# Norm roots signalled after the power, a token's root moved into VectorE's head product, and the forget gates' logarithm awaited where it is used

### What does this kernel compute?

```python
def rms_norm_2(x, g):
    xf = x.astype(jnp.float32)
    y = xf * lax.rsqrt(jnp.mean(xf * xf, axis=-1, keepdims=True) + EPS)
    return (y * g.astype(jnp.float32)).astype(x.dtype)
...
        h = rms_norm_2(x, mix_norm)
        (fq, fk, fv, ff, dq, dk, dv, iq, ik, iw, ga, gb) = split_columns(h @ w_in)

        fq = rms_norm_2(fq.reshape(B, S, N_HEADS_FOX, HEAD_DIM), fox_q_norm)
        fk = rms_norm_2(fk.reshape(B, S, N_HEADS_FOX, HEAD_DIM), fox_k_norm)
        fv = fv.reshape(B, S, N_HEADS_FOX, HEAD_DIM)
        log_f = jax.nn.log_sigmoid((ff + b_forget).astype(jnp.float32))
        o_a = fox_attention(fq, fk, fv, log_f).reshape(B, S, FOX_W)
...
        merged = jax.nn.sigmoid(ga) * (o_a @ w_branch_a) + jax.nn.sigmoid(gb) * (o_b @ w_branch_b)
        x = x + merged @ w_out
```

### What was edited?

GpSimd's `measure` marks the norm's root as ready right after the power; the half root is computed only for the mixer stage, behind it, under a mark of its own that the first gate waits for; the third product is gone. The root per head is no longer multiplied on GpSimd by the token's root: VectorE's `head_norm` takes both factors in one operation. VectorE's `lf2` ends after it has handed the sum to ScalarE; the wait for the logarithm and the two operations behind it move to the head of `lf3`. Six assumed durations of the plan change with this.

```diff
-    "nT": [...], "measure": [("ACT", 1.2), ("DVE", 0.1), ("POOL", 2.2)],
+    "nT": [...], "measure": [("ACT", 1.2), ("DVE", 0.15), ("POOL", 1.0)],
...
-    "lf2": [("DVE", 0.3), ("ACT", 1.6)], "lf3": [("DVE", 0.3)],
+    "lf2": [("DVE", 0.2), ("ACT", 1.6)], "lf3": [("DVE", 1.3)],
...
-    "cumT": [...], "head_square": [("ACT", 0.69), ("DVE", 0.85), ("POOL", 2.9)],
+    "cumT": [...], "head_square": [("ACT", 0.69), ("DVE", 0.85), ("POOL", 2.3)],
...
             def gate_part(k, b):
...
+                if k == 0:
+                    e.wait_ge(roots.sem, roots.after(("r_half", b)))
...
                 e.tensor_scalar(u1, e1, 1.0, None, ALU.add).then_inc(dve_out.sem, dve_out.mark(("lf2", b)))
+
+            def lf3(b):
+                z, e1, u1 = lt[:, b, 0, :], lt[:, b, 1, :], lt[:, b, 2, :]
                 e.wait_ge(act_out.sem, act_out.after(("lf2", b)))
                 e.tensor_scalar(u1, u1, -1.0, 2.0 ** -24, ALU.add, ALU.max).then_inc(chain.sem, chain.mark())
                 e.wait_ge(chain.sem, chain.n)
                 e.reciprocal(u1, u1).then_inc(chain.sem, chain.mark())
-
-            def lf3(b):
-                z, e1, u1 = lt[:, b, 0, :], lt[:, b, 1, :], lt[:, b, 2, :]
                 e.wait_ge(chain.sem, chain.n)
                 e.tensor_tensor(e1, e1, u1, ALU.mult).then_inc(chain.sem, chain.mark())
...
                 e.wait_ge(roots.sem, roots.after((name, b)))
-                e.tensor_tensor(y, x3, stat[:, b, 48:56].unsqueeze(2).broadcast_to([P, 8, 64]), ALU.mult).then_inc(pairs.sem((name, b)), 1)
+                e.scalar_tensor_tensor(out=y, in0=x3, scalar=r_(b), in1=stat[:, b, 48:56].unsqueeze(2).broadcast_to([P, 8, 64]),
+                                       op0=ALU.mult, op1=ALU.mult).then_inc(pairs.sem((name, b)), 1)
...
-                e.tensor_tensor(r_(b), r_half(b), half[:, 0:1], ALU.pow).then_inc(roots.sem, roots.mark())
-                settle()
-                e.tensor_tensor(r_half(b), r_(b), half[:, 8:9], ALU.mult).then_inc(roots.sem, roots.mark())
-                settle()
-                e.tensor_tensor(r_square_half(b), r_half(b), r_(b), ALU.mult).then_inc(roots.sem, roots.mark(("r", stage, b)))
+                e.tensor_tensor(r_(b), r_half(b), half[:, 0:1], ALU.pow).then_inc(roots.sem, roots.mark(("r", stage, b)))
+                if stage == "mix":
+                    settle()
+                    e.tensor_tensor(r_half(b), r_(b), half[:, 8:9], ALU.mult).then_inc(roots.sem, roots.mark(("r_half", b)))
...
-                e.tensor_tensor(st, st, half[:, 0:8], ALU.pow).then_inc(roots.sem, roots.mark())
-                settle()
-                e.tensor_tensor(st, st, r_(b).broadcast_to([P, 8]), ALU.mult).then_inc(roots.sem, roots.mark((name, b)))
+                e.tensor_tensor(st, st, half[:, 0:8], ALU.pow).then_inc(roots.sem, roots.mark((name, b)))
```

More of the change, by code:

```diff
@@ L118 @@
     "bias_rows": [("PE", 0.5), ("DVE", 0.4), ("POOL", 0.1)],
-    "nT": [("PE", 0.44), ("ACT", 0.55), ("DVE", 0.64)], "measure": [("ACT", 1.2), ("DVE", 0.1), ("POOL", 2.2)],
+    "nT": [("PE", 0.44), ("ACT", 0.55), ("DVE", 0.64)], "measure": [("ACT", 1.2), ("DVE", 0.15), ("POOL", 1.0)],
     "post": [("ACT", 1.55), ("DVE", 0.2), ("POOL", 0.8, "side"), ("DVE", 1.5)], "h_add": [("DVE", 1.5)],
@@ L135 @@
     "dk": [("DVE", 0.5), ("PE", 0.44), ("ACT", 0.6)], "ikT": [("PE", 0.22), ("ACT", 0.56)], "lf1": [("DVE", 0.5), ("ACT", 1.6)],
-    "lf2": [("DVE", 0.3), ("ACT", 1.6)], "lf3": [("DVE", 0.3)],
+    "lf2": [("DVE", 0.2), ("ACT", 1.6)], "lf3": [("DVE", 1.3)],
     "index": ([("PE", 0.9), ("ACT", 0.6)], [("PE", 0.96), ("ACT", 1.05)]), "index_sum": ([("DVE", 1.4)], [("DVE", 1.9)]),
     "top": ([("DVE", 0.6)], [("DVE", 0.9)]), "sel": [("DVE", 0.7)], "cum": [("PE", 0.3), ("DVE", 0.15)],
-    "cumT": [("PE", 0.15), ("DVE", 0.3)], "head_square": [("ACT", 0.69), ("DVE", 0.85), ("POOL", 2.9)],
+    "cumT": [("PE", 0.15), ("DVE", 0.3)], "head_square": [("ACT", 0.69), ("DVE", 0.85), ("POOL", 2.3)],
     "head_norm": [("DVE", 1.4)], "head_turn": [("PE", 0.44), ("ACT", 0.6)], "fv": [("ACT", 0.69)], "gate": [("ACT", 1.4)],
@@ L604, in r_half @@
             return stat[:, b, 5:6]
-        def r_square_half(b):
-            return stat[:, b, 6:7]
         def signal(name, by=1):
```

### Where does the old version spend its time?

The page is one execution under the profiler, slowest core; times in us unless marked ns, Lnnn a source line. Parts: engine busy times, 40 slices in busy tenths (PEclk is TensorE's granted clock), DMA queues, the critical chain, the costliest instruction groups (busy, mean ns, idle before and its releaser), DMA issues.

```text
span 1611.6 us, 19823 instructions
## 1 busy us (share of the span) xinstructions
PE 1582.6 (98%) x7742; PEld 1306.5 (81%) x7742; DVE 961.6 (60%) x1258; ACT 810.4 (50%) x1075; POOL 73.6 (5%) x127
## 2 busy tenths in 40 slices
PE   7999999999999999999899999999999999999998
PEld 6888888888888888888778888888887777888887
DVE  6665568556553756447665643755457877666542
ACT  5544455455543655446554543654457444455431
POOL 2000011010000100001010000100002110000000
PEclk9999999999999999999999999999999999999999
DMA  7765566556554666455256554655564433565551
GB/s 260 245 187 170 183 222 209 158 194 223 168 198 144 192 206 207 159 170 170 80 182 209 186 180 158 209 175 179 171 194 141 127 122 108 193 209 173 180 167 69
DMA packets 129997, 285.17 MB, mean 177 GB/s; under 512 B 15522, under 2 KB 30112, under 8 KB 129904
## 3 DMA queue, kind: packets, MB, share of 16 engines
q1 hardware_dynamic: 126784, 275.37, 52.9%
q0 software_dynamic: 2640, 7.59, 1.7%
q10 hardware_dynamic: 480, 0.93, 0.2%
HBM read 282.78 MB, written 1.06 MB: 176 GB/s over the span
## 4 chain that ended last, share of the span: by engine, by line
PE 95%; DVE 2%; ACT 1%; DMA 0%; issue 0%; POOL 0%; SPq 0%; DVEq 0%; ACTq 0%
PE ps L966 29%; PE ps L968 29%; PE ps L967 29%; PE ps L956 4%; PE ps L1185 1%; DVE w_lo L1495 0%; PE ps L1038 0%; PE ps L1155 0%; PE ps L1151 0%; PE ps L1138 0%; DMA w_raw<-in_ffn_w_up 0%; PE ps L1148 0%; PE ps L1143 0%; PE ps L1140 0%; DVE stat L1741 0%
## 5 line engine op out<-in xcount | busy, mean ns | idle before, releaser
L1495 DVE SCALAR_TENSOR_TENSOR w_lo<-w_raw,gcol,w_hi 128x1024 fp32r<-128x1024 f32 (+4 forms) x412 | 448.7, 1121 | 234.7 <-ACT w_hi L1261 233.4
L966 PE MATMUL ps<-w_hi,nT_hi 128*128 128x512 f32 (+2 forms) x1504 | 578.8, 385 | 2.5 <-DVE nT_lo L1504 1.5
L968 PE MATMUL ps<-w_hi,nT_lo 128*128 128x512 f32 (+2 forms) x1504 | 566.1, 376 | 0.0
L967 PE MATMUL ps<-w_lo,nT_hi 128*128 128x512 f32 (+2 forms) x1504 | 565.3, 376 | 0.0
L1261 ACT ACTIVATE w_hi<-w_raw,gcol 128x1024 fp32r<-128x1024 f32 (+4 forms) x412 | 406.7, 1018 | 239.2 <-PE ps L968 229.0
L966 PEld LDWEIGHTS ps<-w_hi,nT_hi 128*128 128x128 f32 x1504 | 285.1, 190 | 52.4 <-issue 3.0
L968 PEld LDWEIGHTS ps<-w_hi,nT_lo 128*128 128x128 f32 x1504 | 285.0, 189 | 52.5
L1490 DVE TENSOR_TENSOR w_lo<-w_raw,w_hi 128x1024 fp32r<-128x1024 f32 x172 | 208.7, 1223 | 196.1 <-ACT w_hi L1253 195.1
L967 PEld LDWEIGHTS ps<-w_lo,nT_hi 128*128 128x128 f32 x1504 | 285.8, 190 | 47.3
L1253 ACT ACTIVATE w_hi<-w_raw 128x1024 fp32r<-128x1024 f32 x172 | 180.7, 1058 | 206.3 <-PE ps L968 198.8
L966 PE MATMUL ps<-w_hi,f_hT_hi 128*128 128x512 f32 x528 | 209.0, 396 | 0.0
(11 more groups left out here) (287 smaller groups left out, 1050.3 us busy)
## 6 DMA issues: line engine op xcount, KB each, us to landing
w_raw<-in_ffn_w_gate SPq DMA_DIRECT2D x264, 256.0 KB, 3.1
w_raw<-in_ffn_w_up SPq DMA_DIRECT2D x264, 256.0 KB, 4.0
w_raw<-in_ffn_w_down SPq DMA_DIRECT2D x132, 512.0 KB, 4.2
w_raw<-in_w_in SPq DMA_DIRECT2D x36, 512.0 KB, 4.2
w_raw<-in_gmlp_w_in SPq DMA_DIRECT2D x32, 512.0 KB, 4.9
w_raw<-in_gmlp_w_out SPq DMA_DIRECT2D x16, 512.0 KB, 4.2
w_raw<-in_mla_w_o SPq DMA_DIRECT2D x8, 512.0 KB, 3.9
w_raw<-in_w_out SPq DMA_DIRECT2D x8, 512.0 KB, 4.6
```

Of the source, the lines that this page charges most:

```text
L966: e.matmul(dst, x[0], w[0], start=start, stop=False, skip_group_check=True)
L967: e.matmul(dst, x[0], w[1], start=False, stop=False, skip_group_check=True)
L968: return e.matmul(dst, x[1], w[0], start=False, stop=stop, skip_group_check=True)
L1495: ins = e.scalar_tensor_tensor(out=w_lo[:, j % SPLIT, at], in0=w_raw[:, j % RAW, at], scalar=gcol[:, row:row + 1], in1=hi[:, at].bitcast(F ...
```

### How fast was the old version?

| what | value |
|---|---|
| time, median of 3 (lowest to highest) | 1613.53 us (1613.41 to 1615.43) |
| the profiled execution's own time, its span | 1613.43 us, 1611.6 us |
| TensorE (PE) busy | 1582.6 us, 98% |
| VectorE (DVE) busy | 961.6 us, 60% |
| ScalarE (ACT) busy | 810.4 us, 50% |
| GpSimd (POOL) busy | 73.6 us, 5% |
| GpSimd's two products after each norm's power, median | 0.19 us each, 18 times each |
| mean granted TensorE clock (share of full speed) | 0.995 |

### Did it help?

Run time went down by 0.54%.

The changed kernel takes 1605.44 us (median of four runs, 1604.70 to 1606.37), the kernel before 1614.22 us beside it: a ratio of 0.9946, with a 95% interval from 0.9934 to 0.9959, or 8.8 us less between the medians. The profiled execution took 1605.94 us, against 1613.43 us before: 7.5 us less.

A forecast was written before the change was run, and what follows sets the result against it. The prediction took TensorE to bound the kernel, busy 1582.6 of 1611.6 us. It summed 2.3 us of the `x_lf` wait and 0.4 us of slow clock to 2.7 off 1613.5, giving 1610.8 us, range 1606.5 to 1615.5.

The forecast's parts named there:

- the slow clock behind the wait: TensorE after the `x_lf` wait: about eight products at a lower clock cost 1.5 us; a shorter wait saves a quarter, 0.4 us.
- the reordering of the heads and the attention: TensorE's order under the new costs: could add two or three waits on unready scores or transposes, 1 to 1.5 us each.
- the earlier roots: Norm roots on GpSimd: two products of about 0.19 us fewer free nothing TensorE lacks, since no listed wait is on them.
- The wait for `x_lf`: Forget gates, token block 1: `x_lf` about 1.0 us earlier, cumulative sum 1.4 us later; about 2.3 of 3.7 us goes.
- The way to the slower side: Heads and attention: reordering adds two or three TensorE waits with a slow clock behind, near 1617 us; chance of slower 0.18.

### Why was the prediction right about the forget gates and too small by three terms?

**The main cause** is the new order of TensorE's instructions, which the changed durations bring. With the old code and the new durations alone the kernel took 1608.27 us against 1614.03 us, 5.8 of the 8.8 us; with the new code and the old durations, which leave TensorE's order as it was, it took 1610.41 us, 3.6 us less. In the profiled executions 7.5 us went, and TensorE's idle time and slow clock in four places add up to nearly all of them: 2.5 us of the wait for the forget gates' `x_lf` (3.66 to 1.15), 1.7 us of slow clock behind that wait, 2.4 us of other waits in the heads and the attention (3.24 to 0.82), and 0.8 us of the wait for `m_kT`, the transposed keys of the latent attention (1.49 to 0.65). The other 1.3 us between the medians lie between executions, and no trace shows them. The forget gates' part of the change alone, its code with its two durations, took the kernel to 1605.92 us. It brings nearly all of the 8.8 us because its two durations also move the order of the heads and the attention; no run has those two without the code.

The prediction's sum was 2.7 us. Three of its steps failed: the slow clock behind the wait counted at a quarter, 0.4 us, where 1.7 us went; the reordering of the heads and the attention left out of the sum, where it took away 2.4 us of waits; and the earlier roots put at nothing, where they gave 0.8 us.

**The wait for `x_lf`: right, in both halves.** The prediction put `x_lf` about 1.0 us earlier, because top-k rounds would fill VectorE's 1.28 us of waiting, and the cumulative sum a unit of six products, 1.4 us, later. With all of the code and the old durations the wait fell by 1.1 us (3.66 to 2.55); with the durations alone by 1.4 (3.66 to 2.26); with both by 2.5. The prediction said 2.3.

**The slow clock behind it: undervalued.** The prediction saw the products behind the wait start every 0.43 us in place of 0.23, worth 1.5 us, and counted a quarter of it, 0.4 us. All of it went. The granted clock of TensorE in that stretch (us, busy times of the engines, then the granted clock, 0.57), before:

```profile
1248.00:1252.00 4.00, 4.00 (x12) 3.09 (x12) 3.82 (x11) 1.87 (x4) 0.68 (x1) 0.57 0.02 6
```

Here 4 us at 0.57 of the clock lose 4 x 0.43 = 1.7 us; with the change the products behind the wait run at 0.23 us throughout. No row stood behind the quarter, and it was too low. But the length of the wait does not settle it by itself: behind 2.55 us (the new code with the old durations) the clock stayed full, while behind 2.26 us (the old code with the new durations, in another order) it was granted at 0.50 for 6.4 us. Each of these is one profiled execution, and what decides between them is open; that all of it went here is in part luck.

**The new order: taken for a risk only.** The prediction named the reordering of the heads and the attention as the way in which the time could come out slower, and put nothing of it in the sum. It was a gain of 2.4 us of waits. TensorE before (start, duration, instruction, in brackets the wait ahead of it), in the second block of the first attention:

```profile
1295.00 0.49 PE L1140 MATMUL ps<-x_fkT,x_fqT 64*128 64x128 f32 x4
1295.42 0.71 PE L1151 MATMUL ps<-x_ncumT,cst 8*128 8x128 f32 x4
1297.00 1.12 PE L1185 MATMUL ps<-x_p,x_fv 128*64 128x128 f32 x16 [0.88 <-DVE x_p L1739]
1299.56 1.12 PE L956 MATMUL ps<-cst,work 128*128 128x128 f32 x4 [1.44 <-DVE work L1887]
```

and after:

```profile
1288.12 0.70 PE L1148 MATMUL ps<-x_ncumT,cst 8*128 8x128 f32 x4
1288.75 0.50 PE L963 MATMUL ps<-w_hi,nT_hi 128*128 128x512 f32 x1
...
1290.02 0.40 PE L965 MATMUL ps<-w_hi,nT_lo 128*128 128x512 f32 x1
1290.35 1.14 PE L1182 MATMUL ps<-x_p,x_fv 128*64 128x128 f32 x16
1292.32 0.66 PE L953 MATMUL ps<-cst,work 128*128 128x128 f32 x4 [0.82 <-DVE work L1887]
```

Before, the scores, the next product with the values and a head's transposes stand in a row, and TensorE waits for VectorE to take the scores out of their bank, and again for the head's product. After, a unit of six weight products stands between the scores and the values and fills the first wait. That this is the order and not the lighter GpSimd is shown by the kernel in which one number of the plan was changed, GpSimd's share of `head_square` from 2.9 to 2.3, with all instructions as before: 1610.74 us against 1614.32, with the wait of 0.88 us gone and that of 1.44 down to 0.77. The two durations of the forget gates lead the plan to nearly the same order there, which is why the parts of the change overlap: the forget gates' code and durations alone give 8.1 us, the rest of the change alone (the roots' code and durations) 4.5, and all of it 8.8.

**The earlier roots: not nothing.** The prediction argued that no listed wait of TensorE is on a GpSimd root, so the two products behind the power free nothing. In the latent attention they did lie on a chain that ends in a wait of TensorE; the list names only its last link, ScalarE's `m_kT`. VectorE, GpSimd, ScalarE and TensorE before:

```profile
739.79 2.21 DVE L1495 SCALAR_TENSOR_TENSOR w_lo<-w_raw,gcol,w_hi 128x1024 fp32r<-128x1024 f32 x2
739.95 1.52 POOL L1950 TENSOR_TENSOR stat<-stat,half 128x1 f32<-128x1 f32 x1 [2.24 <-DVE stat L1519]
741.55 0.49 POOL L1952 TENSOR_TENSOR stat<-stat,half 128x1 f32<-128x1 f32 x1
742.13 0.19 POOL L1954 TENSOR_TENSOR stat<-stat 128x1 f32<-128x1 f32 x1
742.35 0.69 ACT L1361 ACTIVATE m_nat<-ps,stat 128x512 f32<-128x512 f32 x1 [0.73 <-POOL stat L1954]
...
743.70 0.58 ACT L1354 ACTIVATE m_kT<-ps 128x512 f32<-128x512 f32 x1
744.33 0.39 PE L966 MATMUL ps<-cT_hi,w_hi 128*128 128x256 f32 x1 [1.49 <-ACT m_kT L1354]
```

and ScalarE and TensorE after:

```profile
741.71 0.68 ACT L1358 ACTIVATE m_nat<-ps,stat 128x512 f32<-128x512 f32 x1
...
743.05 0.58 ACT L1351 ACTIVATE m_kT<-ps 128x512 f32<-128x512 f32 x1
743.69 0.39 PE L963 MATMUL ps<-cT_hi,w_hi 128*128 128x256 f32 x1 [0.65 <-ACT m_kT L1351]
```

Before, ScalarE stood idle for 0.73 us until the second product came; after, its activation follows the one ahead of it at once. `m_kT` then starts 0.65 us earlier in the trace after (743.05 for 743.70), though this stage begins 0.2 us later there, and TensorE waits 0.65 us for its bank instead of 1.49. The wait is 0.65 us in the three profiled kernels with the new roots' code (all of the change, all of its code with the old durations, and the roots' code with their durations), and 1.5 us in the four without it. From the end of the power to the end of the second product it was 0.85 us here, because the first product took 0.49 us in place of its median of 0.19. At 0.8 us, this term is the smallest of the four.

**The way to the slower side** that the prediction named, two or three more waits with a slow clock behind them, did not come; TensorE waited less often in the mixer, two or three times instead of six, in each of the profiled kernels whose order changed.

### What carries over to other kernels?

Where the order of instructions follows from a table of assumed durations, a number in that table is a change of the program: one of them was worth 3.6 us here with no instruction changed, so compare the two orders before pricing the code. Price a wait of TensorE together with the products behind it, since they can run at the slow clock: 1.7 us behind a wait of 3.66 us here, nothing behind one of 2.55 us and 3.4 us behind one of 2.26 us, so give it a range and not a share. And before calling an engine's work off the path, follow each listed wait back two links, because the list names only the engine that came last.

### What did the runs show of the hardware?

GpSimd's small operations stretched beside VectorE's weight splits. In the kernel before, the power of 128 x 1 took 0.55 us as a median, and 1.52 us where it began 0.16 us into a split; it ended at 741.47 us, 0.41 us behind that split's end (741.06). The product behind it took 0.49 us in place of 0.19 and ended at 742.04 us, as the second split did (742.00). The two splits, each by itself:

```profile
739.79 1.27 DVE L1495 SCALAR_TENSOR_TENSOR w_lo<-w_raw,gcol,w_hi 128x1024 fp32r<-128x1024 f32 x1
740.99 1.01 DVE L1495 SCALAR_TENSOR_TENSOR w_lo<-w_raw,gcol,w_hi 128x768 fp32r<-128x768 f32 x1
```

The Trainium skill, in "SBUF — State Buffer", section "Who interferes with whom", states that a VectorE instruction with two SBUF inputs contends with a GpSimd instruction that reads SBUF. The trace agrees for GpSimd's side, with 0.97 us more for the power and 0.30 us more for the product. VectorE lost nothing that shows: the second split ran beside the end of the power and took 1.01 us, as long as the next one of its size did while GpSimd stood idle (742.52 to 743.53 us).

TensorE's clock fell to half behind a wait of 3.66 us and behind one of 2.26 us, and stayed full behind one of 2.55 us. It also fell where TensorE had not waited just before: both slow stretches that the changed kernel has left in the mixer stand behind a run of attention scores and transposes. The second of them:

```profile
1299.10:1302.40 3.30, 3.30 (x13) 3.01 (x13) 3.12 (x6) 1.36 (x2) 0.00 (x0) 0.50 0.41 150
```

Runs of one kernel also differ by the clock: with the one number changed the profiled run had a mean granted clock of 0.998 and took 1608.44 us, while seven of the ten runs had 0.996 and took 1610.1 to 1612.0.
